# Streaming encoder step: scan tile loop written out, its side work re-dealt, output turns moved, and three layer norms rearranged

## What was changed

- The turns of a head's ten outputs (`turn_outputs`) move from the end of the head into the next head's projection, behind its first 96 products; the last head's stay at the end.
- In each attention tile, the turns of the softmax weights come ahead of the piece of the scan's projection, no longer behind it.
- The scan's tiles are written out. VectorE's tail of the last tile is cut in three parts (`head_spread`, `scale_heads`, `finish`), the front of the next in smaller ones, and they are dealt over the levels. The turns of a tile's keys and values follow its Gram products. Gate and output turns, and the low-rank products on TensorE, move too; `shifted` rows are half mixed two tiles ahead; some tiles get a second or third buffer.
- In the first and second norms GpSimd's gain and offset are folded into two VectorE instructions. The `h2` tile gets a second buffer, and the load of `mem_wo` and the store of `out_mem_v` move from the end of the `w_out` stage into the memory stage.
- `y_rows` is no longer filled with zeros; ScalarE writes `ALPHA * h2` there in the memory stage. The experts stage does not load `h2` any more, and `combine` reads the sum alone. ScalarE takes the row statistics of four of its nine tiles, and GpSimd has no part in it.

```diff
+                    if n:
+                        pe.wait_ge(o_scaled, h + 1)
+                        turn_outputs(bank)
...
                 for u in range(10):
                     if u < 9:
                         scores(u + 1)
+                    turn_weights(u)
+                    if u < 9:
                         n = FIRST_BLOCKS + u // 3
                         project(HEAD_BLOCKS * h + n, u % 3, n % HEAD_BLOCKS, h + n // HEAD_BLOCKS)
                     weighted_values(u)
-                pe.wait_ge(o_scaled, h + 1)
-                for q in range(3):
-                    o = bank()
-                    for u in range(4 * q, min(4 * q + 4, 10)):
-                        mm = nc.tensor.transpose(o[:, (u % 4) * P:(u % 4) * P + P], osb[:, u, :], ident[:])
-                    mm.then_inc(pj_full, 1)
                 assert job[0] == JOBS
 
-            pe.wait_ge(pj_evac, 1 + JOBS * HEADS)
+            last_job = [0]
...
-            solve(0, 0, 0)
-            with eng.Fori(0, (PT - 2) // 2) as i:
-                solve(2 * i + 1, 1, 0)
-                solve(2 * i + 2, 0, 0)
-            solve(PT - 1, 1, 0)
+            for t in range(PT):
...
                 level(t, 1)
-                if not first(t):
-                    tail(t - 1, 1 - u)
-                level(t, 2)
                 if not sample:
                     shift(t + 1, after_is_sample(t))
+                level(t, 2)
+                if not first(t):
+                    head_spread(t - 1, 1 - u)
                 level(t, 3)
                 if not sample:
-                    gate_input(t + 1, 1 - u)
+                    gate_input(t + 1)
+                    decay_sums(t + 1, after_is_sample(t))
                     level(t, 4)
-                    decay_sums(t + 1, after_is_sample(t))
+                    invert_norms(t + 1)
+                if not first(t):
+                    scale_heads(t - 1, 1 - u)
+                if not sample:
                     level(t, 5)
-                    invert_norms(t + 1)
+                    scale_keys(t + 1)
                     channel_values(t + 1, 1 - u, after_is_sample(t))
+                if not first(t):
+                    finish(t - 1, 1 - u)
...
                         mm.then_inc(gram[g], 1)
+                turns(t, u)
...
-            pool.wait_ge(cin, 32)
-            for j in range(NT):
-                pool.wait_ge(normed, j + 1)
-                nc.gpsimd.tensor_tensor(r[:, j % 2, :], r[:, j % 2, :], g[:], ALU.mult).then_inc(scaled, 1)
-                pool.wait_ge(scaled, j + 1)
...
+                if j == 0:
+                    dve.wait_ge(cin, 32)
+                link(nc.vector.scalar_tensor_tensor(r[:, u, :], r[:, u, :], st[:, u, 0:1], g[:], ALU.subtract,
+                                                    ALU.mult))
                 dve.wait_ge(root, j + 1)
                 link(nc.vector.reciprocal(st[:, u, 4:5], st[:, u, 3:4]))
-                nc.vector.tensor_scalar(r[:, u, :], r[:, u, :], st[:, u, 0:1], st[:, u, 4:5], ALU.subtract,
-                                        ALU.mult).then_inc(normed, 1)
-
-
-def memory_and_router(nc, ident, ch_, upper, ones, wq, wo, wq_in, wo_in, mkT, mv, mixT, h1_d, h2_d, io):
+                nc.vector.scalar_tensor_tensor(r[:, u, :], r[:, u, :], st[:, u, 4:5], b[:], ALU.mult,
...
+            def sum_rows(t):
+
+                act.wait_ge(r_ready, t + 1)
+                if t >= 1:
+                    act.wait_ge(y0_out, 32 * t)
+                for n in range(2):
+                    ins = nc.scalar.activation(y0[n], r[:, t % 2, HALF * n:HALF * n + HALF], ACT.Copy, scale=ALPHA)
+                ins.then_inc(y0_made, 1)
...
+            def row_sums(n):
+
+                t = BY_ACT[n]
+                act.wait_ge(y_in[t], 16)
+                nc.scalar.activation(square[:, 0, n, :], r[:, t, :], ACT.Copy, accum_out=st[:, t, 5:6]).then_inc(total, 1)
+
+            def row_squares(n):
+
+                t = BY_ACT[n]
+                act.wait_ge(mean_known, n + 1)
+                act.wait_ge(total, n + 1)
+                nc.scalar.activation(square[:, 1, n, :], r[:, t, :], ACT.Square, bias=st[:, t, 6:7],
+                                     accum_out=st[:, t, 7:8]).then_inc(squares, 1)
+
...
+            def spread(t):
+
+                if t in BY_ACT:
+                    dve.wait_ge(squares, BY_ACT.index(t) + 1)
+                    V.tensor_scalar(st[:, t, 0:1], st[:, t, 6:7], -1.0, None, ALU.mult)
+                    link(V.tensor_scalar(st[:, t, 2:3], st[:, t, 7:8], 1.0 / D, LN_EPS, ALU.mult, ALU.add))
+                else:
+                    dve.wait_ge(y_in[t], 16)
+                    for k in range(2):
+                        ins = V.bn_stats(bn[:, t, k, :], r[:, t, HALF * k:HALF * k + HALF])
+                    link(ins)
+                    link(V.bn_aggr(st[:, t, 0:2], bn[:, t].rearrange("p n s -> p (n s)")))
+                    link(V.tensor_scalar(st[:, t, 2:3], st[:, t, 1:2], LN_EPS, None, ALU.add))
                 dve.nop().then_inc(var, 1)
...
+            def apply(t):
+
...
+                link(V.reciprocal(st[:, t, 4:5], st[:, t, 3:4]))
+                V.scalar_tensor_tensor(r[:, t, :], r[:, t, :], st[:, t, 4:5], b[:], ALU.mult,
+                                       ALU.add).then_inc(ready, 1)
```

More of the change, by code:

```diff
@@ L432, in _, with last_bank @@
                 nc.scalar.activation(rst[:, 1, :], rst[:, 0, :], ACT.Sqrt).then_inc(rms_sqrt, 1)
[L433 to L438, removed]
-                assert job[0] == JOBS
+                assert job[0] == JOBS
+            last_job = [0]
+            def last_bank():
+                j = last_job[0]
+                last_job[0] += 1
+                act.wait_ge(pj_full, JOBS * HEADS + j + 1)
+                return psT[:, j % 2, :]
+            outputs(mixT[:, 3 + HEADS, :], last_bank)
         @block.tensor
@@ L444, in _, with turn_outputs @@
             pe.nop().then_inc(pv_done, 1)
+            def turn_outputs(bank):
+                for q in range(3):
+                    o = bank()
+                    for u in range(4 * q, min(4 * q + 4, 10)):
+                        mm = nc.tensor.transpose(o[:, (u % 4) * P:(u % 4) * P + P], osb[:, u, :], ident[:])
+                    mm.then_inc(pj_full, 1)
             def project(n, q, b, turn):
@@ L720, in _ @@
             sp.dma_start(Ss[:], io["state"]).then_inc(cin, 16)
-            with sp.Fori(0, PT) as t:
+            for t in range(PT):
                 sp.wait_ge(x_used, 1 + t)
-                sp.dma_start(x[:, :, 0:P + 1], pa_d[:, :, ds(P * t, P + 1)]).then_inc(x_got, 16)
+                sp.dma_start(x[:, :, 0:P + 1], pa_d[:, :, P * t:P * t + P + 1]).then_inc(x_got, 16)
             sp.wait_ge(x_used, 1 + PT)
@@ L993, in front, with tail @@
                 shift(t, sample)
-                gate_input(t, u)
+                gate_input(t)
                 decay_sums(t, sample)
                 invert_norms(t)
+                scale_keys(t)
                 channel_values(t, u, sample)
+            def tail(t, u):
+                head_spread(t, u)
+                scale_heads(t, u)
+                finish(t, u)
             dve.nop().then_inc(x_used, 1)
@@ L1015, in _, with half_mix @@
         def _(act):
-            def half_mix(t, sample):
+            def half_mix(t, sample, part):
                 act.wait_ge(x_got, 16 * t + 16)
-                act.wait_ge(tr, 1 + 4 * t)
-                for n in range(NB):
+                if part == 0 and t >= 1:
+                    act.wait_ge(ch_ready, t)
+                if part == 1:
+                    act.wait_ge(tr, 1 + 4 * t)
+                for n in ((0, 1, 2, 3, 4, 5, 6, 7, 12, 13), (8, 9, 10, 11))[part]:
                     if sample:
@@ L1092, in solve @@
             def solve(t, u, sample):
+                token_values(t, u)
+                if not sample:
+                    half_mix(t + 1, after_is_sample(t), 1)
                 level(t, 0, sample)
                 level(t, 1, sample)
+                if not sample:
+                    lora_inputs(t + 1)
+                    key_squares(t + 1)
+                level(t, 2, sample)
+                if not sample:
+                    rates(t + 1)
+                level(t, 3, sample)
+                if not sample:
+                    decays_of(t + 1, 1 - u)
+                    norm_roots(t + 1)
                 if not first(t):
@@ L1121, in solve @@
                     act.wait_ge(in_mm[g], t + 1)
-                    nc.scalar.copy(o[:, 4 * g:4 * g + 4, :], ps[:, 4 * g + 2, 256:512].rearrange(
+                    nc.scalar.copy(os_[:, u, 4 * g:4 * g + 4, :], ps[:, 4 * g + 2, 256:512].rearrange(
                         "p (h k) -> p h k", k=64)).then_inc(in_copied[g], 1)
-                if not sample:
-                    token_values(t + 1, 1 - u)
+                if not first(t):
+                    output(t - 1)
+                if t + 2 <= PT:
```

(53 more changed lines are left out.)

287 lines of the change are left out of this document (150 added, 137 removed).

## What the kernel has to compute

```python
p   = x @ w_in                                    # rwkv columns and attention columns
mix = concat(rwkv7(p_a), diff_attention_alibi(p_b)) @ w_out
h1  = layer_norm(alpha * x + mix)
h2  = layer_norm(alpha * h1 + mem_attend(h1, mk, mv, wq, wo))
y   = layer_norm(alpha * h2 + hier_moe(h2))       # top-2 of 32 experts, 512 wide

# rwkv_scan, one step for each row and head
sa = einsum('bhvk,bhk->bhv', s, -kk_t)
s  = s * w_t + sa * (kk_t * a_t) + v_t * k_t      # broadcast to 64 x 64
o  = einsum('bhvk,bhk->bhv', s, r_t)
# after the scan: group norm of o over 64, gain and offset, plus bonus * v, times the gate g
```

## Where the time went without the edit

| what | us |
|---|---|
| median of the runs | 2693.15 |
| the profiled execution | 2694.01 |
| its span | 2692.2 |
| TensorE matmul busy | 2279.7 (85%) |
| VectorE busy | 757.4 (28%) |
| ScalarE busy | 585.8 (22%) |
| GpSimd busy | 359.0 (13%) |
| attention stage | about 0 to 630 |
| scan | about 630 to 1210 |
| `w_out`, first norm, memory keys and values | about 1210 to 1415 |
| memory attention and router | about 1415 to 1860 |
| routing and experts | about 1860 to 2634 |
| `combine` | 2634 to 2692 |

### One profiled run, no edit

One profiled execution on the slowest core, in us unless ns is written; L12 is line 12 of the kernel. 1 busy time (PEld: TensorE's weight loads), 2 busy tenths in 40 slices (PEclk: granted clock), 3 DMA queues, 4 the chain that ended last, 5 costly groups with the idle time before them and its releaser, 6 DMA issues. The chain is left out here.

```text
span 2692.2 us, 45864 instructions
## 1 busy us (share of the span) xinstructions
PE 2279.7 (85%) x18942; PEld 1709.6 (64%) x18942; DVE 757.4 (28%) x1907; ACT 585.8 (22%) x1496; POOL 359.0 (13%) x484
## 2 busy tenths in 40 slices
PE   7989989894777877877996999995799999999990
PEld 4656565653667767743445768673687878787860
DVE  1130303032566667541110232333211111111116
ACT  1241313134444544300001212120011110101012
POOL 5000000000121111102220010012211111111115
PEclk9999999996788988978998999987799999999995
DMA  6221121112001000008225122201899999999953
GB/s 184 58 65 47 44 60 51 42 35 69 16 16 30 16 16 17 4 16 320 78 109 194 53 70 71 71 24 41 305 343 350 339 356 333 355 323 339 329 190 145
DMA packets 201937, 372.01 MB, mean 138 GB/s; under 512 B 10833, under 2 KB 92881, under 8 KB 201554
## 3 DMA queue, kind: packets, MB, share of 16 engines
q1 hardware_dynamic: 192306, 335.53, 35.4%
q0 software_dynamic: 9504, 34.61, 4.9%
HBM read 318.07 MB, written 52.04 MB: 137 GB/s over the span
## 5 line engine op out<-in xcount | busy, mean ns | idle before, releaser
L2345 PEld LDWEIGHTS pH<-gathered_T,moe_w 128*128 128x128 f32 x4096 | 461.5, 193 | 7.2 <-issue 7.2
L2345 PE MATMUL pH<-gathered_T,moe_w 128*128 128x128 f32 x4096 | 461.5, 276 | 0.0
L452 PE MATMUL ps_proj<-xT,w_block 128*128 128x384 f32 x672 | 233.4, 502 | 17.6 <-DMA xT<-in_xT_ 10.4
L2355 PE MATMUL pY<-moe_w,hidden_T 128*128 128x512 f32 x512 | 230.3, 592 | 0.0
L452 PEld LDWEIGHTS ps_proj<-xT,w_block 128*128 128x128 f32 x672 | 127.1, 194 | 117.3 <-issue 21.0
L2355 PEld LDWEIGHTS pY<-moe_w,hidden_T 128*128 128x128 f32 x512 | 92.3, 190 | 91.8 <-issue 91.8
L2401 DVE TENSOR_TENSOR sigmoid<-sigmoid,pH 128x512 f32<-128x512 f32 x32 | 22.0, 687 | 450.4 <-ACT sigmoid L2389 450.4
L1776 PE MATMUL pS<-h_T,mem_wq 128*128 128x128 f32 x1152 | 132.8, 278 | 10.6 <-ACT h_T L1900 10.6
L1511 PE MATMUL ps_mix<-w_out,mixT 128*128 128x512 f32 x288 | 126.1, 598 | 15.7 <-DMA w_out<-in_w_out 15.7
L1776 PEld LDWEIGHTS pS<-h_T,mem_wq 128*128 128x128 f32 x1152 | 131.1, 194 | 12.9 <-ACT h_T L1900 12.9
L476 PE MATMUL psT<-xT,w_head 128*128 128x384 f32 x384 | 133.2, 511 | 1.6 <-ACT mixT L438 1.6
(11 more groups left out here) (431 smaller groups left out, 3289.7 us busy)
## 6 DMA issues: line engine op xcount, KB each, us to landing
moe_w<-in_moe_w SPq DMA_DIRECT2D x96, 2048.0 KB, 14.2
mixT<-in_cache_mem_kT SPq DMA_DIRECT2D x8, 1024.0 KB, 6.4
cache_mem_v<-in_cache_mem_v SPq DMA_DIRECT2D x8, 1024.0 KB, 4.9
pa_tile<-pa_rows SPq DMA_DIRECT2D x8, 903.0 KB, 5.5
w_block<-in_w_in SPq DMA_DIRECT2D x14, 512.0 KB, 4.1
w_head<-in_w_in SPq DMA_DIRECT2D x12, 512.0 KB, 6.5
h<-h_rows SPq DMA_DIRECT2D x10, 512.0 KB, 3.5
xT<-in_xT_ SPq DMA_DIRECT2D x3, 1536.0 KB, 11.3
```

Source lines behind the costliest of these rows:

```text
L452: mm = nc.tensor.matmul(psP[:, 0:CH], w[:, b, k, :], xT[:, k, CH * q:CH * q + CH], start=k == 0, stop=k == KT - 1)
L2345: mm = nc.tensor.matmul(pH[:, u, z, P * n:P * n + P], w[:, u, k, P * n:P * n + P], xT[:, u, k, :], start=k == 0, stop=k == KT - 1)
L2355: mm = nc.tensor.matmul(pY[:, z, :], hT[:, u, k, :], w2[:, u, k, HALF * z:HALF * z + HALF], start=k == 0, stop=k == 3)
```

## Expected

TensorE was taken to bound most of the span, with short waits where the change acts, and VectorE only the end. Terms of 40 + 80 + 17 + 17 = 154 us gave about 2538 us, range 2490 to 2595.

## Measured

Change in run time: -5.0%.

| | before | after |
|---|---|---|
| median, us | 2690.17 (2685.89 to 2693.19) | 2555.06 (2549.81 to 2557.88) |
| ratio | | 0.9497, interval 0.9473 to 0.952 |
| profiled execution, us | 2694.01 | 2557.88 |
| span, us | 2692.2 | 2556.1 |
| TensorE matmul busy | 2279.7 (85%) | 2251.0 (88%) |

The account below looks back on a forecast made before the run.

Parts of the forecast that it names:

- Attention, 40 us forecast: Attention stage: moved head-end turns, 24 us, and softmax weights turned ahead of the projection piece, 16 us, together gain 40 us.
- The turned weights: Attention tiles: TensorE's 19.9 us wait of the weighted values for turned weights goes behind the projection piece; 16 us counted.
- The head ends: Attention: three of four head ends lose TensorE waits of 4.72 and 0.55 us plus some 3 us of clock; 24 us.
- The clock: Attention: the pause at a head's end also costs some 3 us of clock in the next 96 products.
- The scan, 80 us forecast: Scan: dealt-out tail, norms, key and value turns, loop border and clock give about 10 us a tile, 80 for eight.
- the wait for y_level: Scan: VectorE's tail behind level 1 held y_level back, 39.7 us in all; dealt out, most of it goes.
- 3 us a tile for turning the keys and values under the mask: Scan: turns of keys and values now lie under the mask and first inverse; 3 us a tile.
- 1 us a tile for the norms: Scan: a gain of about 1 us per tile was added for the norms.
- 1 to 2 us a tile for the loop border and the clock: Scan: 1 to 2 us a tile for the loop border and for the clock, below 1.00 in most windows.
- Between the stages, 17 us forecast: Memory stage: 12 us of its 21.1 us starting wait for h1 go, and 5 us at its end by GpSimd's two passes.
- Combine, 17 us forecast: Combine: nine 1.24 us additions go, four 1.30 us statistics go to ScalarE, passes slowed beside GpSimd shorten; 17 us less.
- The other side: Softmax weights late in 36 attention tiles, VectorE's finish part adding 3 us or more per scan tile; 2710 us, slower chance 0.02.

## Review

### Why the prediction was right about the sum and wrong about its terms

The forecast was 2538 us with a range of 2490 to 2595; measured were 2555.06 us, 135.1 us less than before, where 154 were forecast. The main cause of the gain is that work which TensorE waited for now runs under its products: 107.4 of the 136.1 us that the span lost were idle time of TensorE, and most of the gain lies in two stages. The attention stage lost 49.1 us. With the softmax weights turned ahead of the projection piece alone, the kernel took 2661.68 us for 2688.68, and with the head outputs moved alone 2670.48; the two shortened the stage by 25.9 and 21.8 us, 47.7 of the 49.1. The scan lost 46.1 us. Written out, with keys and values turned behind the Gram products, it took 2672.11 us for 2692.88, about half of the scan's gain. The rest came with the scan's other edits, of which the largest deals VectorE's work over more gaps; they were not run one by one.

- **Attention, 40 us forecast, 49.1 measured. The mechanism was right, one size was off.** The turned weights were put at 16 of the 19.9 us waited. The row of the sample tiles, another 4.5 us, was left out of the sum, and no reason was given for 16 in place of 19.9. The edit alone gave 27.0 us, some 4 of them outside these waits, and softmax was not late for it: the turns waited 3.4 us, as against 3.7 before. The head ends were put at 24 us, from 5.3 us of waits and 3 us of slow start each. Alone they gave 18.2 us by the medians and 21.5 by the start of the scan; the slow products behind the pause went (longest 590 ns for 1010). The forecast left out that the first head now turns ten empty tiles too, which takes 1.93 us.
- **The clock.** The prediction took 3 us a head from one pair of rows, 34.14 us for 96 products against 31.12 at the first head. In the kernel before, with the pauses, the four heads ran at granted clocks of 0.95 to 0.98; with the outputs moved alone the first three ran at 0.99 to 1.00. The 43.5 us behind the first pause, all of them busy, had 0.93 before and 45 us at the same place 1.00 without the pause. The Trainium skill, "TensorE: Matmul & The Clock Gate", in "Part 1: The HAM clock gate", says that "the default state is throttled, and activity releases the throttle". By that rule a pause is paid for again in the products behind it. The traces agree: the slowest product behind a pause took 1010 ns, that of the kernel without the pauses 590. Less waiting did not by itself raise the clock over a whole head, though: with only the softmax weights turned ahead, and the pauses left in, the first three heads ran at 0.94 to 0.95.
- **The scan, 80 us forecast, 46.1 measured: this is the step that failed.** Ten us a tile were forecast, 4.8 were gained (52.0 to 47.25), so the eight tiles gave 38.2 us for the 80; the other 7.9 lie ahead of the first prompt tile and behind the last, where nothing was forecast. TensorE was busy for 41.2 of the 52.0 us, so the ten were nearly all of its 10.9 us of idle time. Measured were 3.6 us less idle time and 1.2 us less busy time. Its terms, one by one:
  - That most of the wait for y_level, the operand of each level, would go once VectorE's tail was dealt out: it fell from 39.7 to 26.5 us. The tail behind level 1 was replaced by the shift, and TensorE waits 2.6 us for it. The shift took 3.75 us in its old gap and takes 5.15 in the new one, where GpSimd's level masks run beside it. With the shift put back behind level 2, the wait fell to 5.7 us and one of 28.7 us for the low-rank inputs came instead, and the kernel was some 8 us slower than the changed one. The shift is at the head of a chain of its own, so in this order of TensorE's work the wait only moved.
  - 3 us a tile for turning the keys and values under the mask: that move alone gave 5.5 us in all, 0.7 a tile. The 20.5 us waited for x_transposed went, and 10.7 us came back at the state products, which waited for VectorE.
  - 1 us a tile for the norms: that wait was 11.8 us before and 10.3 after, so it gave next to nothing.
  - 1 to 2 us a tile for the loop border and the clock: writing out alone gave 12.3 us by the medians, 1.5 a tile, and 2.2 a tile by the traces, more in the tiles at a border (3.4 to 4.2 us) and 0.4 to 2.3 in the others. The size was about right; that the tiles inside the loop gain too was not foreseen.
- **What the deal itself is worth.** With writing out and moved turns alone, tiles last 49.6 us, with all of the scan's edits 47.25. With the tail split but the front back in its old places they last 52.2 us and the kernel takes 2603.32 us, 48 more than the changed one. So the split tail did not pay without the earlier front: with shift and group norm sums in one gap TensorE waits up to 6.22 us, in two gaps 2.6, and the wait for the norms grew from 10.3 to 18.7 us. Whether the earlier front would pay with the tail left whole is open.
- **Between the stages, 17 us forecast, 26.4 measured.** The wait for h1 fell from 21.1 to 4.8 us, 16.3 for the 12 forecast, since the memory stage no longer starts behind a weight load and a store. Before, these two were issued at 1413.55 and 1414.16 us at the end of the `w_out` stage and took some 14 and 16 us to land, and the load of h1 was issued at 1430.74; 14.7 us of the gain are seen in the stage. At the memory stage's end 5 were forecast and 11.7 came. The kernel before shows a wait of 10.0 us there of TensorE for GpSimd's last pass, which is gone, so 5 was too little. But the same code took 5.6 us more or less there from one trace to the next, so the gain of the change is 6 to 12 us. No run separated it.
- **Combine, 17 us forecast, 12.8 measured.** The stretch from VectorE's first work to its last fell from 47.0 us to 39.6 (2513.50 to 2553.06), and GpSimd's two passes behind it, 4.7 us, went; the forecast named one of them. The additions went (18.2 us with their slowdown beside GpSimd), and so did 5.2 us of statistics. The forecast put at nothing what VectorE takes over: its passes for gain and offset rose from 4 (4.9 us) to 18 (23.1 us), 18.2 us more. It also missed the order of waits: VectorE asks for ScalarE's sums of tile 2 before it finishes tile 0, and waits 3.52 us for that tile's rows; then ScalarE's table load of 1.28 us stands ahead of the first square root.
- **The experts, nothing forecast, 1.7 us measured.** TensorE was full there, and the h2 loads that went showed no gain: with this stage untouched its length varied by 2.1 us from trace to trace.
- **The other side.** It was named as late softmax and a finish part that lengthens each scan tile. Neither came: the wait of the turns for softmax was 3.7 us before and is 4.2 in the changed kernel, and the state products wait 3.1 us in all for VectorE, as against 3.5 before. What stands between them and level 5 now are the bonus and gate products.

The errors had different signs, 34 us too much in the scan (42 in its tiles) and 4 in combine, 9 too little in attention and 9 between the stages. That the sum came within 19 us of the forecast is in part luck: without the two terms that were too small it would have been 38 us off.

### What to carry to other kernels

Before a gain per tile is forecast, subtract the bottleneck engine's busy time from the tile: what is left is the ceiling, save for what a higher granted clock takes off the busy time (1.2 us a tile here). A forecast near it says that no wait is left: here 10 of 10.9 us were forecast and 3.6 were gained. When an engine is freed of work, count who takes the work over: here 18.2 us of passes came to VectorE. When work is moved out of one gap, look at what moves in and what hangs on that work: here the piece that took the gap had a deadline of its own, and moving it on only moved the wait. A move worth its full wait is one whose copy gets independent products to hide under, like the turned softmax weights; a move towards another engine's chain is worth what that chain's slack is. Before a difference of a few us in one stage is given a cause, compare traces in which that stage's code is the same.

### What the runs showed of the hardware that was not expected

Writing a hardware loop out made not only the tiles at its borders shorter (3.4 to 4.2 us each) but also those inside it, by 0.4 to 2.3 us, with the same products; on TensorE it also took away empty instructions and waits on computed values. Slower fetching of the longer code did not show: no tile got longer. A square root between two functions of another table cost ScalarE two loads of 1.28 us a tile.

VectorE's instructions with two operands in on-chip memory got slower where GpSimd worked on such operands too. In the kernel before, an addition of 1024 columns took 1.24 us alone and 3.25 beside GpSimd's gain pass, and the fourteen instructions of the shift took 3.75 us with GpSimd idle. In the changed kernel the shift lies beside GpSimd's level masks and takes 5.15 us, with TensorE waiting 2.6 us for what follows it; in its old place behind level 2, but beside masks, it took 5.00. The middle value of a shift instruction is 0.34 us, and those that meet a mask take up to 0.81. In return the two passes of the group norm's gain and offset take 0.69 us each. In the kernel before they took 1.10 to 1.26 and 1.10 us in the seven tiles where masks ran beside them, and 0.69 in the two where GpSimd was idle:

```profile
878.54 5.15 DVE L830 SCALAR_TENSOR_TENSOR shifted<-pa_tile,mu,shifted 128x128 f32<-128x128 f32 x14
...
880.97 1.80 POOL L796 TENSOR_TENSOR level_n<-grams,level_masks 128x256 f32<-128x256 f32 x2 [1.77 <-PE ps_rwkv L1291]
...
900.61 0.69 DVE L912 TENSOR_TENSOR o_rwkv<-o_rwkv,gn_w 128x512 f32<-128x512 f32 x1
```

The Trainium skill, "SBUF — State Buffer", in "SBUF: two separate sides", calls the pair of ports that the two engines share an exclusive lock, which a VectorE instruction with two inputs in that memory and a GpSimd instruction that reads it take in turn. The rows agree in that both engines' instructions stretch where they overlap: GpSimd's gain pass took 2.35 us alone and 3.33 beside the addition.
